# One oldest-first pool of eight PSUM banks in place of two rings of four

## The chip, the cores and the metric

The kernel runs on one Trainium2 chip, on all 8 of its cores. Each core takes one batch element (4,096 tokens of 1,024 numbers) through the whole layer; the cores exchange nothing. The time is device microseconds of the slowest core.

A core has five instruction streams that run each in its own order and meet only at semaphores: TensorE (PE in the rows, its weight loads PEld), VectorE (DVE), ScalarE (ACT), GpSimd (POOL) and SyncE (SP). TensorE writes its results to PSUM, which has eight parts, called banks here, each 128 partitions by 512 float32. VectorE and ScalarE read the banks and free them.

## The reference

```python
n = rms_norm(h, norm_mix)
h = h + token_mixers(n, ...)            # A) gated linear recurrence, forward + backward, in chunks of 64
                                        # B) attention in a window of |i-j| <= 128, rotary, sink logits
                                        # sigmoid(gate_r)*y_rec + sigmoid(gate_a)*y_att, then @ w_out
n = rms_norm(h, norm_mem)
h = h + memory_cross_attention(n, rms_norm(mem), ...)      # 4 heads, 256 memory rows
n = rms_norm(h, norm_ffn)
u, g = split(n @ w_up, 2)               # D_FF = 2816
h = h + (silu(conv3(g)) * u) @ w_down
return rms_norm(h, final_norm)
```

## The kernel before

The sequence is cut into eight tiles of 512 tokens. In a first pass (u = 0 to 7, from the last tile to the first) the kernel runs the backward recurrence and stores what the second pass needs to HBM. In the second pass tile ti does the forward recurrence (u = 8 + ti), the window attention, the gates, the merge and the output projection, then memory attention; into it are woven the last MLP of the tile before. This text calls the second pass of one ti a **block**: block 0 has no MLP beside it, block ti of 1 to 7 has the 22 up stages `("up", ti-1, jf)` of tile ti-1 and, from block 2 on, the down projection `("dn", ti-2, j)` and the final norm (`fin`) of tile ti-2. After block 7 the MLP of tile 7 stands almost alone: 22 ups in a row and 8 downs.

`stage_order` writes out by hand one list of stages. Each engine's program walks that same list and issues its own part of every stage (`for pos, st in enumerate(order)`), so an engine may be several stages ahead of another but never changes the order. Nothing else schedules. A wait is put ahead of an instruction by `Lane.wait_ge`, and holds up all that stands behind it on that engine.

A **group** is one accumulation of matmuls into one bank, such as the eight of `project`. Ahead of its first matmul a group calls `take`, which gives it a bank and makes TensorE wait until the last reader of that bank's former content has counted its semaphore. The backward pass and the MLP (recurrence outputs of u < 8, `pu`, `pg`, `dn`, the final norm's sum) draw on ring "Y", banks 0 to 3 in turn; all else on ring "X", banks 4 to 7 in turn. There are 1,926 groups.

The stages that the text speaks of, with the names in the rows:

- `("up", ti, jf)`: TensorE makes `pu` and `pg` (8 matmuls each, L421). ScalarE copies edges and starts the convolution (L924 to L926), VectorE ends it (L1247, L1249, L1251). Only in the *next* up stage (or `uf` after the last) ScalarE writes the tanh back into the `pg` bank (`gate`, L910) and VectorE multiplies (`product`, L1233 to L1236, writes `XF`, counts `s_si` for `pg` and `s_fx` for `pu`). A weight slot of ring B holds one up.
- `("at", ti, k, kvh)`: window attention of block a = 4 ti + k, key head kvh: `po` (probabilities by values, L579) of block a-1, scores `sc` (L588) of block a, and for kvh = 1 the transposes `oT` (L596) of block a-2. VectorE divides `po` (L1145 to L1150, writes `oatok`, counts `s_od`); `oT` needs that for its own block.
- `("sc", u, p)`: one pair of chunks of the recurrence: outputs `o` (L514, L521) of pair p-1, scores `A` (L535), two state updates `Up` (L547).
- `gr`, `og1`, `og2`: the recurrence's gate, norm and product; the last (L1171, counts `s_og`) is what `yr` needs.
- `("m", ti, j)`: two gates `gr_`, `ga_` (8 matmuls each) and two branch projections `yr`, `ya` (4 each).
- `finM`, `nmM`: sums of squares of a norm (L431) and, on ScalarE, its root (L750, L752); `nmN` on VectorE scales (L984).
- `("mh", ti, h)`: a head of memory attention.

Of the kernel before, what the change touches and what calls it, by code (L numbers as in the profile page):

```python
# [21 lines left out]
JF = DFF // 128  # L22
# [212 lines left out]
def build_program(SEQ):  # L235
# [157 lines left out]
    def pe_program():  # L393
        pe = Lane(nc.tensor)
        PE = nc.tensor
        at = {"pos": 0, "X": 0, "Y": 0}
        bank_free = {}

        def take(ring, key, sem, n):
            b = (4 if ring == "X" else 0) + at[ring] % 4  # L400
            at[ring] += 1
            if b in bank_free:
                pe.wait_ge(*bank_free[b])
            bank_free[b] = (sem, n)
            bank_of[key] = b
            return PS[b]
# [26 lines left out]
        def fz(u):  # L433
# [4 lines left out]
            for hd in range(4):  # L438
# [54 lines left out]
        def kT(u):  # L493
# [3 lines left out]
            for half in range(2):  # L497
                ps = take("X", ("kT", u, half), S("ktok"), 2 * u + half + 1)
# [25 lines left out]
        def sc(u, p):  # L524
# [26 lines left out]
        def q(ti, half):  # L551
            for j in (2 * half, 2 * half + 1):
                r = 8 + 4 * ti + j
                w = weights("A", f"q{j}", S("qa"), 2 * r + 2)
                for i in range(2):
                    ps = take("X", ("r", r, i), S("rt"), 2 * r + i + 1)
                    project(ps, w, i * 1024, lambda k: nA[:, k, :]).then_inc(S("qa"), 1)

        def gr(ti):
            for hd in range(4):  # L560
                if hd % 2 == 0:
                    w = weights("A", f"gr{hd // 2}", S("gr"), 4 * ti + hd + 2)
                ps = take("X", ("gr", ti, hd), S("sgr"), 4 * ti + hd + 1)
                project(ps, w, hd % 2 * 1024, lambda k: nA[:, k, :]).then_inc(S("gr"), 1)

        def att(ti, k, kvh):
            rows = slice(64 * kvh, 64 * kvh + 64)
            if 1 <= k <= 4:
                a = 4 * ti + k - 1
                po = take("X", ("po", a, kvh), S("od"), 3 * (2 * a + kvh) + 3)  # L570
# [11 lines left out]
            if k <= 3:  # L582
# [24 lines left out]
        def m(ti, j):  # L607
# [4 lines left out]
            ps = take("X", ("gr_", e), S("sgg"), 2 * e + 1)  # L612
# [3 lines left out]
            ps = take("X", ("ga_", e), S("sgg"), 2 * e + 2)  # L616
# [978 lines left out]
```

## Time and profile before

| what | value |
|---|---|
| time, median of 3 runs | 3202.66 us (3185.78 to 3213.31) |
| the profiled execution's own time | 3198.98 us |
| its span, slowest core (core 7) | 3197.4 us |
| spans of the eight cores | 3162.3 to 3197.4 us |
| PE busy / weight loads | 80% / 36% of the span |
| DVE / ACT / POOL busy | 54% / 41% (ACT 1329.3 us) / 2% |
| granted TensorE clock, mean of core 7 | 0.901 of full speed |
| DMA | 438.79 MB, 137 GB/s on the mean |

The rows below are all of core 7, and of one execution; its sum is made against 3198.98 us. The share of busy time is a mean over stages with different limits, and a busy PE at a lower clock does less. Of a wait the profile names what ended it last.

### The profile page before, as it was taken

What the parts mean: (1) busy time and instruction counts of PE and PEld (TensorE: products, weight loads), DVE (VectorE), ACT (ScalarE), POOL (GpSimd) and SP (SyncE); (2) the same over time, 40 slices, a digit from 0 to 9 for tenths busy, and PEclk for the clock granted to TensorE, in tenths of its full rate; (3) what the DMA queues carried; (4) which work ended last, traced back from release to release, by engine and by line L of the source; (5) the groups of instructions that cost most, each with busy time, mean ns of one, the idle gap of its engine ahead of it and who ended that gap; (6) DMA issues with size and microseconds to landing.
All of it is one profiled execution on the core that took longest, in us unless ns stands there. A gap on an engine that the chain in (4) does not pass through costs nothing.

```text
span 3197.4 us, 42366 instructions; the slowest of 8 cores (3162.3 to 3197.4 us)
## 1 busy us (share of the span) xinstructions
PE 2567.2 (80%) x13252; PEld 1166.5 (36%) x13252; DVE 1742.4 (54%) x3104; ACT 1329.3 (42%) x2307; POOL 72.9 (2%) x136
## 2 busy tenths in 40 slices
PE   3667767368779988998899799979997999789774
PEld 1333334123334443443344334434343444334332
DVE  1665665443555465565556555565555656555451
ACT  2555564333443534444344525352534353434221
POOL 0000000000000000000000000000000000000000
PEclk9877878579789999998999899989998999899997
DMA  7768759894334435543644364427442743363434
GB/s 177 143 142 159 156 123 191 136 141 137 106 104 139 139 118 156 160 139 105 163 140 138 99 177 134 150 85 186 137 138 78 204 139 119 91 179 90 119 107 145
DMA packets 120118, 438.79 MB, mean 137 GB/s; under 512 B 11968, under 2 KB 14304, under 8 KB 113248
## 3 DMA queue, kind: packets, MB, share of 16 engines
q1 hardware_dynamic: 97888, 330.32, 34.9%
q0 software_dynamic: 22016, 105.76, 18.1%
q8 instruction: 116, 1.90, 0.2%
q14 instruction: 98, 0.80, 0.1%
HBM read 430.18 MB, written 82.35 MB: 160 GB/s over the span
## 4 chain that ended last, share of the span: by engine, by line
PE 57%; DVE 15%; DMA 12%; ACT 9%; issue 7%; DVEq 1%; ACTq 0%; SPq 0%; POOL 0%; POOLq 0%
PE ps L421 42%; PE ps L692 9%; DMA sb_WR<-wscr 7%; DVE sb_cF L1233 1%; DVE sb_Vs L1112 1%; DMA sb_par<-par 1%; DVE sb_XF L1236 1%; DVE sb_nA L984 1%; DMA obscr<-sb_cF 1%; ACT ps L910 1%; PE ps L431 1%; DMA sb_oatok<-pos 1%; DVE sb_BQ L1035 1%; ACT L910 1%; DVE sb_cF L1249 1%
## 5 line engine op out<-in xcount | busy, mean ns | idle before, releaser
L421 PE MATMUL ps<-sb_nF,sb_WR 128*128 128x512 bf16 x3136 | 780.0, 404 | 135.4 <-DVE sb_XF L1236 119.4
L421 PE MATMUL ps<-sb_nA,sb_WR 128*128 128x512 bf16 x2880 | 690.5, 395 | 62.9 <-DMA sb_WR<-wscr 38.9
L421 PEld LDWEIGHTS ps<-sb_nF,sb_WR 128*128 128x128 bf16 x3136 | 316.2, 103 | 571.8 <-issue 265.3
L421 PEld LDWEIGHTS ps<-sb_nA,sb_WR 128*128 128x128 bf16 x2880 | 288.3, 101 | 444.9 <-issue 139.7
L421 PE MATMUL ps<-sb_XA,sb_WR 128*128 128x512 bf16 x1536 | 352.3, 383 | 8.8 <-DVE sb_XA L1171 4.0
L692 PE MATMUL ps<-sb_XF,sb_WR 128*128 128x512 bf16 x1408 | 317.5, 382 | 30.4 <-DVE sb_XF L1236 15.7
L1233 DVE SCALAR_TENSOR_TENSOR sb_cF<-ps,sb_cF 128x512 f32<-128x512 f32 x176 | 121.1, 688 | 246.0 <-ACT ps L910 246.0
L421 PEld LDWEIGHTS ps<-sb_XA,sb_WR 128*128 128x128 bf16 x1536 | 151.5, 99 | 196.2 <-issue 21.2
L692 PEld LDWEIGHTS ps<-sb_XF,sb_WR 128*128 128x128 bf16 x1408 | 134.4, 98 | 205.2 <-issue 53.6
L859 ACT ACTIVATE sb_PT<-ps 128x512 bf16<-128x512 f32 x188 | 98.8, 600 | 257.5 <-PE ps L588 257.1
L924 ACT COPY sb_ucar<-ps 128x1 f32<-128x1 f32 x176 | 27.8, 158 | 404.6 <-PE ps L421 401.1
L1181 DVE SCALAR_TENSOR_TENSOR sb_MG<-sb_MG,ps 128x512 f32<-128x512 f32 x128 | 87.2, 687 | 171.1 <-PE ps L421 171.1
L834 ACT CAST sb_S<-sb_Vs 128x512 bf16<-128x512 f32 x126 | 77.6, 616 | 242.8 <-DVE sb_Vs L1112 242.8
L881 ACT ACTIVATE sb_MG<-ps 128x512 f32<-128x512 f32 x128 | 76.3, 597 | 235.7 <-PE ps L421 235.7
L742 ACT ACTIVATE sb_LF<-sb_hT 128x512 bf16<-128x512 f32 (+1 forms) x200 | 111.7, 611 | 107.8 <-DVE sb_hT L1263 40.6
L910 ACT ACTIVATE ps<-sb_cF 128x512 f32<-128x512 f32 x176 | 105.3, 598 | 116.4 <-DVE sb_cF L1251 115.7
L1249 DVE SCALAR_TENSOR_TENSOR sb_cF<-ps,sb_cwh,sb_cF 128x511 f32<-128x511 f32 x176 | 131.9, 750 | 19.6 <-DVE sb_cF L1247 0.9
L1251 DVE SCALAR_TENSOR_TENSOR sb_cF<-ps,sb_cwh,sb_cF 128x510 f32<-128x510 f32 x176 | 131.7, 748 | 18.9
L926 ACT ACTIVATE sb_cF<-ps,sb_cwh 128x512 f32<-128x512 f32 x176 | 139.7, 794 | 0.2
L1263 DVE TENSOR_TENSOR sb_hT<-sb_hT,ps 128x512 f32<-128x512 f32 x64 | 43.9, 686 | 152.0 <-PE ps L692 152.0
L1236 DVE TENSOR_TENSOR sb_XF<-sb_cF,ps 128x511 bf16<-128x511 f32 x176 | 119.7, 680 | 0.2 <-issue 0.2
L1247 DVE TENSOR_TENSOR sb_cF<-sb_cF,sb_bnd 128x2 f32<-128x2 f32 x176 | 27.8, 158 | 160.4 <-ACT sb_cF L926 160.4
(192 smaller groups left out, 2873.7 us busy)
## 6 DMA issues: line engine op xcount, KB each, us to landing
sb_WR<-wscr SPq DMA_DIRECT2D x531, 512.0 KB, 3.8
wscr<-wall POOLq DMA_DIRECT2D x32, 1024.0 KB, 20.6
sb_hT<-x SPq DMA_DIRECT2D x8, 2048.0 KB, 30.3
sb_hT<-x POOLq DMA_DIRECT2D x7, 2048.0 KB, 14.5
out<-sb_hT POOLq DMA_DIRECT2D x6, 2048.0 KB, 20.0
obscr<-sb_cF SPq DMA_DIRECT2D x32, 256.0 KB, 10.9
sb_nA<-ntscr POOLq DMA_DIRECT2D x8, 1024.0 KB, 6.6
sb_BQ<-obscr POOLq DMA_DIRECT2D x8, 1024.0 KB, 6.9
```

Source lines behind the costliest of these rows:

```text
L421: mm = PE.matmul(ps[:, 0:N], w[:, o + k * 128:o + k * 128 + 128], rhs(k), start=(k == 0), stop=(k == nk - 1))
L692: mm = PE.matmul(ps[:, 0:N], dnw["w"][:, f % 16 * 128:f % 16 * 128 + 128], rhs(k), start=(k == 0), stop=(k == JF - 1))
L742: act(squares_home(kind, k)[:, 0:N], src[:, k, c0:c0 + N], AF.Square).then_inc(S("sq"), 1)
L834: copy(S16[:, n % 2], Vs[:, :, :]).then_inc(S("s16"), 1)
L859: act(PT[:, kvh * 3 + s, :], PS[bank_of["sc", a, kvh, s]][:, :], AF.Exp, scale=0.125).then_inc(S("pexp"), 1)
L910: act(PS[bank_of["pg", i]][:, :], cF[:, i % 3, :], AF.Tanh).then_inc(S("gt"), 1)
L926: act(cF[:, i % 3, :], pg[:, :], AF.Identity, scale=cwh[:, 44 + jf:45 + jf], bias=cwh[:, 66 + jf:67 + jf]).then_inc(S("c0"), 1)
L1181: stt(t, t, 1.0, PS[bank_of[y, e]][:, :], ALU.add, ALU.mult).then_inc(S("mg"), 1)
L1233: stt(cc, PS[bank_of["pg", i]][:, :], 1.0, cc, ALU.add, ALU.mult).then_inc(S("si"), 1)
L1236: tt(XF[:, jf, 1:T], cc[:, 1:T], PS[bank_of["pu", i]][:, 0:T - 1], ALU.mult).then_inc(S("fx"), 1)
L1249: stt(cc[:, 1:T], pg[:, 0:T - 1], cwh[:, 22 + jf:23 + jf], cc[:, 1:T], ALU.mult, ALU.add).then_inc(S("cv"), 1)
L1251: stt(cc[:, 2:T], pg[:, 0:T - 2], cwh[:, jf:jf + 1], cc[:, 2:T], ALU.mult, ALU.add).then_inc(S("cv"), 1)
```

## The change

`take` no longer has rings. It looks at all eight banks and gives the one whose last reader has the lowest position in the list of stages; among equals the one that was taken first. For each bank it keeps that position, the running number, and the semaphore and count to wait for. The position is that of the stage that takes the bank, but for `pu` and `pg`, whose last reader stands in the next up stage or in `uf`; `up` looks that up in `where`. Order, number and operands of all instructions stay: only the bank that a group writes to (and its readers read), and with it the semaphore that TensorE waits for, is another.

```diff
-        at = {"pos": 0, "X": 0, "Y": 0}
+        at = {"pos": 0, "taken": 0}
         bank_free = {}
 
-        def take(ring, key, sem, n):
-            b = (4 if ring == "X" else 0) + at[ring] % 4
-            at[ring] += 1
+        def take(key, sem, n, last=None):
+            b = min(range(8), key=lambda i: bank_free.get(i, (-1, 0))[0:2])
+            assert bank_free.get(b, (-1, 0))[0] <= at["pos"], (key, bank_free)
             if b in bank_free:
-                pe.wait_ge(*bank_free[b])
-            bank_free[b] = (sem, n)
+                pe.wait_ge(*bank_free[b][2:])
+            at["taken"] += 1
+            bank_free[b] = (at["pos"] if last is None else last, at["taken"], sem, n)
             bank_of[key] = b
             return PS[b]
...
         def up(ti, jf):
             i = JF * ti + jf
             w = weights("B", f"up{jf}", S("pg"), i + 1)
-            ps = take("Y", ("pu", i), S("fx"), i + 1)
+            last = where[("up", ti, jf + 1) if jf + 1 < JF else ("uf", ti)]
+            ps = take(("pu", i), S("fx"), i + 1, last)
             project(ps, w, 0, lambda k: nF[:, k, :], q=nq("nf", ti)).then_inc(S("pu"), 1)
-            ps = take("Y", ("pg", i), S("si"), i + 1)
+            ps = take(("pg", i), S("si"), i + 1, last)
```

All other calls of `take` only lose their ring. The two places below show TensorE's instructions, the bank as ps0 to ps7 and the semaphores that the instruction waits for.

The first place is TensorE in block 3, stages `("at", 3, 3, 1)` and `("sc", 11, 3)`: `po` of block 14 (L579), three scores (L588), `oT` of block 13 (L596), `o` (first L514, in the changed kernel L515), `A` (L535) and two `Up` (L547). Before:

```order
L579 MATMUL ps7<-sb_Vw,sb_PT 128x65 [waits s_osum,s_pt]
...
L588 MATMUL ps4<-sb_XA,sb_KTw 128x512 [waits s_atm]
L588 MATMUL ps5<-sb_XA,sb_KTw 128x512 [waits s_U]
L588 MATMUL ps6<-sb_XA,sb_KTw 128x512 [waits s_U]
L596 MATMUL ps7<-sb_conb,sb_oatok 128x128 [waits s_od]
...
L514 MATMUL ps4<-sb_ATm,sb_vtok 128x128 [waits s_pexp]
...
L535 MATMUL ps5<-sb_XA 128x128 [waits s_pexp]
...
L547 MATMUL ps6<-sb_vtok,sb_ktok 128x128 [waits s_pexp]
...
L547 MATMUL ps7<-sb_vtok,sb_ktok 128x128 [waits s_oac]
```

In the changed kernel:

```order
L579 MATMUL ps0<-sb_Vw,sb_PT 128x65 [waits s_osum,s_pt]
...
L588 MATMUL ps6<-sb_XA,sb_KTw 128x512 [waits s_atm]
L588 MATMUL ps2<-sb_XA,sb_KTw 128x512 [waits s_U]
L588 MATMUL ps7<-sb_XA,sb_KTw 128x512 [waits s_U]
L596 MATMUL ps3<-sb_conb,sb_oatok 128x128 [waits s_fx]
...
L515 MATMUL ps1<-sb_ATm,sb_vtok 128x128 [waits s_si]
...
L535 MATMUL ps0<-sb_XA 128x128 [waits s_od]
...
L547 MATMUL ps6<-sb_vtok,sb_ktok 128x128 [waits s_pexp]
...
L547 MATMUL ps2<-sb_vtok,sb_ktok 128x128 [waits s_pexp]
```

`oT` no longer takes the bank of the `po` four groups ahead of it (`s_od`) but that of the `pu` of up 0 (`s_fx`; its product is in stage up 1); it is `A` now that takes the bank of that `po`.

The second place is TensorE in block 3 from `("up", 2, 4)` to `("up", 2, 5)`: `pu`, `pg`, then `gr_`, `ga_`, `yr`, `ya` of `("m", 3, 0)`, the final norm's sum (L431, in the changed kernel L432), `pu`, `pg`. Before:

```order
L421 MATMUL ps1<-sb_nF,sb_WR 128x512 [waits s_rB1,s_fx]
...
L421 MATMUL ps2<-sb_nF,sb_WR 128x512 [waits s_si]
...
L421 MATMUL ps5<-sb_nA,sb_WR 128x512 [waits s_rA0,s_ogs]
...
L421 MATMUL ps6<-sb_nA,sb_WR 128x512 [waits s_ogs]
...
L421 MATMUL ps7<-sb_XA,sb_WR 128x512 [waits s_rA1,s_ogs,s_og]
...
L421 MATMUL ps4<-sb_XA,sb_WR 128x512 [waits s_ogs]
...
L431 MATMUL ps3<-sb_LF,sb_conb 128x512 [waits s_fx,s_sq]
...
L421 MATMUL ps0<-sb_nF,sb_WR 128x512 [waits s_rB2,s_si]
...
L421 MATMUL ps1<-sb_nF,sb_WR 128x512 [waits s_fx]
```

In the changed kernel:

```order
L422 MATMUL ps2<-sb_nF,sb_WR 128x512 [waits s_rB1,s_ogs]
...
L422 MATMUL ps5<-sb_nF,sb_WR 128x512 [waits s_ogs]
...
L422 MATMUL ps4<-sb_nA,sb_WR 128x512 [waits s_rA0,s_ogs]
...
L422 MATMUL ps1<-sb_nA,sb_WR 128x512 [waits s_ogs]
...
L422 MATMUL ps7<-sb_XA,sb_WR 128x512 [waits s_rA1,s_fx,s_og]
...
L422 MATMUL ps3<-sb_XA,sb_WR 128x512 [waits s_si]
...
L432 MATMUL ps0<-sb_LF,sb_conb 128x512 [waits s_fx,s_sq]
...
L422 MATMUL ps6<-sb_nF,sb_WR 128x512 [waits s_rB2,s_si]
...
L422 MATMUL ps4<-sb_nF,sb_WR 128x512 [waits s_sgg]
```

`pu` of up 4 waited for the product of up 2 (`s_fx`), which VectorE does in stage up 3, and waits now for a read of `og1` (`s_ogs`). The final norm's sum of squares moved ring Y on by one, so that `pg` of up 5 waited for the product of up 4 (`s_fx`), which VectorE does only in stage up 5 itself; it waits now for the gate `gr_` that ScalarE read in `("m", 3, 0)` (`s_sgg`). `yr` waited for a read of `og1` and waits now for the product of up 2, beside its own wait for the last product of `og2` (`s_og`).

## Rows read from the trace of the kernel before

**Rows 1.** The page, busy time of each engine over the span.
```profile
PE 2567.2 (80%) x13252; PEld 1166.5 (36%) x13252; DVE 1742.4 (54%) x3104; ACT 1329.3 (42%) x2307; POOL 72.9 (2%) x136
```
**Rows 2.** Waits, all engines: who waited for whom, us in total, times, longest.
```profile
PE ps L421 <- DVE sb_XF L1236: 119.4, 50, 5.1
...
PE ps L514 <- ACT sb_cF L839: 100.0, 16, 11.6
...
PE ps L421 <- DMA sb_WR<-wscr: 44.1, 11, 10.1
...
DVE sb_TH L1090 <- DMA sb_BQ<-obscr: 27.1, 1, 27.1
...
PE ps L579 <- DVE sb_TH L1090: 26.9, 1, 26.9
```
**Rows 3.** Timeline, PE in block 3: start, us, what; in brackets idle before, releaser.
```profile
1479.37 0.26 PE L514 MATMUL ps<-sb_ATm,sb_vtok 128*128 128x128 bf16 x1 [4.08 <-DVE sb_oatok L1150]
...
1491.81 0.58 PE L596 MATMUL ps<-sb_conb,sb_oatok 128*128 128x128 bf16 x4 [4.52 <-DVE sb_oatok L1150]
...
1494.19 8.64 PE L421 MATMUL ps<-sb_nA,sb_WR 128*128 128x512 bf16 x32
...
1511.62 0.58 PE L596 MATMUL ps<-sb_conb,sb_oatok 128*128 128x128 bf16 x4 [3.92 <-DVE sb_oatok L1150]
...
1522.69 6.29 PE L421 MATMUL ps<-sb_nF,sb_WR 128*128 128x512 bf16 x16 [4.98 <-DVE sb_XF L1236]
...
1532.27 1.89 PE L421 MATMUL ps<-sb_XA,sb_WR 128*128 128x512 bf16 x8
...
1542.44 3.24 PE L421 MATMUL ps<-sb_nF,sb_WR 128*128 128x512 bf16 x8 [4.83 <-DVE sb_XF L1236]
```
**Rows 4.** Timeline, DVE in the same stretch.
```profile
1478.80 0.42 DVE L1150 TENSOR_TENSOR sb_oatok<-ps,sb_dsm 128x256 bf16<-128x256 f32 x1 [0.17 <-DVE sb_dsm L1147]
...
1488.32 0.68 DVE L1236 TENSOR_TENSOR sb_XF<-sb_cF,ps 128x511 bf16<-128x511 f32 x1
...
1491.23 0.42 DVE L1150 TENSOR_TENSOR sb_oatok<-ps,sb_dsm 128x256 bf16<-128x256 f32 x1
...
1524.23 2.73 DVE L1171 SCALAR_TENSOR_TENSOR sb_XA<-sb_TH,sb_sm,sb_XA 128x512 bf16<-128x512 f32 x4
```
**Rows 5.** Windows of block 3: PE, PEld, DVE, ACT, POOL busy; PEclk; DMA.
```profile
1522.70:1529.00 6.30, 6.30 (x17) 2.25 (x18) 5.50 (x9) 3.28 (x7) 0.00 (x0) 0.57 0.01 3
...
1545.60:1559.30 13.70, 13.70 (x65) 6.17 (x64) 10.46 (x18) 4.69 (x11) 0.71 (x1) 1.00 0.55 157
```
**Rows 6.** Timeline, PE, later in block 3 and early in block 4.
```profile
1635.03 6.43 PE L421 MATMUL ps<-sb_nF,sb_WR 128*128 128x512 bf16 x16 [3.11 <-DVE sb_XF L1236]
...
1772.85 0.38 PE L535 MATMUL ps<-sb_XA 128*128 128x128 bf16 x4 [0.89 <-DVE sb_oatok L1150]
```
**Rows 7.** Timeline, DVE, memory attention of block 3.
```profile
1636.58 5.38 DVE L984 SCALAR_TENSOR_TENSOR sb_nA<-sb_hT,sb_par,sb_RS 128x512 bf16<-128x512 f32 x8
...
1685.98 1.29 DVE L1205 TENSOR_TENSOR sb_XA<-ps,sb_MG 128x512 bf16<-128x512 f32 x2 [0.18 <-ACT sb_MG L905]
```
**Rows 8.** Timeline, ACT in the backward pass.
```profile
340.81 0.62 ACT L834 CAST sb_S<-sb_Vs 128x512 bf16<-128x512 f32 x1 [1.11 <-DVE sb_Vs L1112]
...
341.34 0.58 ACT L839 COPY sb_cF<-ps 128x512 f32<-128x512 f32 x1
```
**Rows 9.** Timeline, PE, the last tile's MLP.
```profile
3006.08 7.03 PE L421 MATMUL ps<-sb_nF,sb_WR 128*128 128x512 bf16 x24 [4.83 <-DVE sb_XF L1236]
```
**Rows 10.** Timeline, DVE, the last tile's MLP.
```profile
3010.74 0.16 DVE L1247 TENSOR_TENSOR sb_cF<-sb_cF,sb_bnd 128x2 f32<-128x2 f32 x1 [4.81 <-ACT sb_cF L926]
...
3021.97 0.68 DVE L1233 SCALAR_TENSOR_TENSOR sb_cF<-ps,sb_cF 128x512 f32<-128x512 f32 x1
...
3026.09 0.69 DVE L1233 SCALAR_TENSOR_TENSOR sb_cF<-ps,sb_cF 128x512 f32<-128x512 f32 x1 [0.80 <-ACT ps L910]
...
3103.88 0.69 DVE L1233 SCALAR_TENSOR_TENSOR sb_cF<-ps,sb_cF 128x512 f32<-128x512 f32 x1 [0.80 <-ACT ps L910]
```

More of the change, by code:

```diff
@@ L426, in norm_M @@
             N = MEM if kind == "nk" else 1 if kind == "ep" else T
-            ps = take("Y" if kind in ("fin", "ep") else "X", ("ms", q), S("rs"), 2 * q + 1)
+            ps = take(("ms", q), S("rs"), 2 * q + 1)
             pe.wait_ge(S("conb"), 16)
@@ L444, in fz @@
                     o, n, q = hd % 2 * 1024, nA, None
-                ps = take("X", ("fz", u, hd), S("th"), 4 * u + hd + 1)
+                ps = take(("fz", u, hd), S("th"), 4 * u + hd + 1)
                 project(ps, w, o, lambda k: n[:, k, :], q=q).then_inc(S("fz"), 1)
@@ L458, in ir @@
             for blk in range(4):
-                ps = take("X", ("ir", u, blk), S("vt"), 4 * u + blk + 1)
+                ps = take(("ir", u, blk), S("vt"), 4 * u + blk + 1)
                 for k in range(KC):
@@ L481, in mk @@
             pe.wait_ge(S("nrm"), 8 * nq("nk", 0) + 8)
-            ps = take("X", ("mk", i), S("mkc"), i + 1)
+            ps = take(("mk", i), S("mkc"), i + 1)
             for b in range(2):
@@ L497, in kT @@
             for half in range(2):
-                ps = take("X", ("kT", u, half), S("ktok"), 2 * u + half + 1)
+                ps = take(("kT", u, half), S("ktok"), 2 * u + half + 1)
                 psb = ps[:, :].bitcast(BF16)
@@ L508, in scan_out @@
             o_done = (S("obc"), 4 * u + p + 1) if u < 8 else (S("osum"), 4 * (u - 8) + p + 1)
-            pso = take("Y" if u < 8 else "X", ("o", u, p), *o_done)
+            pso = take(("o", u, p), *o_done)
             pe.wait_ge(S("atm"), 4 * u + p + 1)
@@ L528, in sc @@
                 return
-            ring = "Y" if u < 8 else "X"
             pi, kq, v = pair_of(u, p), scan_home(u), vt_home(u)
-            psA = take(ring, ("A", u, p), S("atm"), 4 * u + p + 1)
+            psA = take(("A", u, p), S("atm"), 4 * u + p + 1)
             pe.wait_ge(S("qt"), 4 * u + 4)
@@ L544, in sc @@
                 p0 = 64 * (chunk_of(u, ci) % 2)
-                psU = take(ring, ("Up", n), S("U"), n + 1)
+                psU = take(("Up", n), S("U"), n + 1)
                 for hd in range(4):
@@ L555, in q @@
                 for i in range(2):
-                    ps = take("X", ("r", r, i), S("rt"), 2 * r + i + 1)
+                    ps = take(("r", r, i), S("rt"), 2 * r + i + 1)
                     project(ps, w, i * 1024, lambda k: nA[:, k, :]).then_inc(S("qa"), 1)
@@ L569, in att @@
                 a = 4 * ti + k - 1
-                po = take("X", ("po", a, kvh), S("od"), 3 * (2 * a + kvh) + 3)
+                po = take(("po", a, kvh), S("od"), 3 * (2 * a + kvh) + 3)
                 pe.wait_ge(S("vwld"), 16 * (ti + 1))
@@ L591, in att @@
                 a = 4 * ti + k - 2
-                ps = take("X", ("oT", a), S("oac"), a + 1)
+                ps = take(("oT", a), S("oac"), a + 1)
                 psb = ps[:, :].bitcast(BF16)
@@ L600, in og1 @@
             for p in range(4):
-                ps = take("X", ("ogm", ti, p), S("ogs"), 5 * ti + p + 1)
+                ps = take(("ogm", ti, p), S("ogs"), 5 * ti + p + 1)
                 pe.wait_ge(S("ogq"), 4 * ti + p + 1)
@@ L611, in m @@
             wg = mg["a"] if j % 2 == 0 else mg["b"]
-            ps = take("X", ("gr_", e), S("sgg"), 2 * e + 1)
+            ps = take(("gr_", e), S("sgg"), 2 * e + 1)
             project(ps, wg, j % 2 * 1024, lambda k: nA[:, k, :]).then_inc(S("mgr"), 1)
@@ L648, in mh @@
                 for mc in range(2):
-                    ps = take("X", ("mss", e, mc), S("mp"), 2 * e + mc + 1)
+                    ps = take(("mss", e, mc), S("mp"), 2 * e + mc + 1)
                     for dc in range(2):
@@ L654, in mh @@
                 e, g = 4 * ti + h - 1, h - 1
-                ps = take("X", ("md", e), S("mrd"), e + 1)
+                ps = take(("md", e), S("mrd"), e + 1)
                 for mc in range(2):
@@ L660, in mh @@
                 for dc in range(2):
-                    ps = take("X", ("mv", e, dc), S("om"), 2 * e + dc + 1)
+                    ps = take(("mv", e, dc), S("om"), 2 * e + dc + 1)
                     for mc in range(2):
@@ L685, in down @@
         def down(tj, j, rhs, N, stage):
-            ps = take("Y", ("dn", 8 * tj + j), S("h3"), 8 * tj + j + 1)
+            ps = take(("dn", 8 * tj + j), S("h3"), 8 * tj + j + 1)
             for k in range(JF):
```

22 lines of the change are left out of this document (11 added, 11 removed).

## The prediction

> **What bounds the kernel now.** I read the page's busy times first: TensorE is the busiest engine at 80% [rows 1], so on the mean it is the one whose idle time and clock count. Then the waits of all engines, where the reader is to see how much of TensorE's idle time ends with a reader of PSUM [rows 2]. The largest line, a projection (L421) that waits for VectorE's product (L1236), is 119.4 us in 50 waits, and no projection of an up reads that product: what it waits for is the bank. The line L514 (`o`) behind ScalarE's copy L839 is 100.0 us in 16 waits, all in the backward pass. Against these stands the line behind DMA, 44.1 us, which no bank can change. Last I read block 3 as the pattern of blocks 2 to 7, on TensorE [rows 3] and VectorE [rows 4], with two windows for the clock [rows 5].
>
> The windows show why a short wait costs more than its length. From 1522.70, right behind an idle 4.98 us, 16 matmuls of 512 columns take 6.29 us, 0.39 each, and the window's granted clock is 0.57, near the lower level (1.2 GHz). In 1545.60 to 1559.30, with no idle time, the clock is 1.00 (2.4 GHz) and 65 matmuls take 13.70 us, 0.21 each [rows 3, 5].
>
> **The change, part by part.** No instruction is added or removed on any engine, and none is moved past another; what changes is which reader TensorE waits for. So each term is a wait that goes, less what is late next.
>
> *Step A, attention and merge, block 3.* In order of time:
> - `o` of pair 1 waited 4.08 at 1479.37, behind L1150, which ends at 1478.80 + 0.42 = 1479.22 [rows 3, 4]. Its new bank is that of an earlier state update and free, so it starts 4 earlier; but the first `Up`, two groups on, takes the bank of that same `po` and waits for the same L1150. What follows gains about 1. `oT` at 1491.81 waited 4.52; the L1150 that it takes its bank from begins at 1491.23 and ends at 1491.65 [rows 3, 4]. Now it waits for the product of up 0, which ends at 1488.32 + 0.68 = 1489.00 [rows 4]. That is 2.7 earlier; but `A`, two groups on, now takes the bank that is free at 1491.65. So `gr` starts only about 2 earlier.
> - `gr` is 32 matmuls in 8.64 [rows 3]; at the pace of the full clock 32 x 0.21 = 6.7. Another 2.
> - `oT` of block 15 waits 3.92 at 1511.62 for L1150 [rows 3], and there it is the transposed data itself that it needs. That wait stays; only as far as VectorE comes to this division earlier, because `gr` ends about 4 earlier, do og1 and og2 behind it move. I take 3 (between 0, where the divisions keep their time, and 5).
> - up 4 waited 4.98 for the product of up 2, then ran at half clock for 6.29. `yr` needs only og2, which VectorE ends at 1524.23 + 2.73 = 1526.96, and started at 1532.27, 5.3 later [rows 3, 4]. With the bank free, up 4 and both gates stand ahead of og2's end, and it is `yr` that waits for og2, some 2.7 us. The 5.3 comes off whole.
> - `pg` of up 5 waited 4.83 and ran 8 matmuls in 3.24 [rows 3]; at 0.21 each these are 1.7. Now it waits for a gate that ScalarE read one stage earlier. Gain 4.8 + 1.5 = 6.3.
>
> Sum of A: 3 + 5.3 + 6.3 = 14.6; I take 14, with 8 (the last term and 2 of the others) and 16 (5 for the first) as ends.
>
> *Step B, memory norm.* up 14 waited 3.11 [rows 6]. Next comes the query projection, whose input VectorE scales from 1636.58 to 1641.96, while up 14 ends at 1635.03 + 6.43 = 1641.46 [rows 6, 7]. Earlier ups only wait there: 1 us, not 3.
>
> *Step C, memory attention.* The output projection needs the multiplication L1205 at 1685.98, which waits 0.18 for ScalarE [rows 7]; banks don't move it: 0.
>
> *Step D, short waits* of `A` and its like for L1150, 0.89 at block 4 [rows 6], and two or three like it in a block: 2.
>
> *Blocks 2 to 7:* 6 x (14 + 1 + 2) = 102. *Block 1* has ups but no final norm, so the shift of ring Y by that norm is not there: A without its last term, 14 - 6 = 8, and D's 2: 10. *Block 0:* the wait of 26.9 at L579 is for a bank whose reader L1090 itself waited 27.1 for DMA [rows 2]. Another bank may be free, but the data that VectorE wants still arrives when it does: 3, between 0 and 10.
>
> *Tail, the last tile's ups.* Here too the norm's sum has moved ring Y on by one, so that `pg` of an up waits for the product of the up just ahead: 4.83 on TensorE [rows 9], and VectorE idles 4.81 at 3010.74 [rows 10]. From 3021.97 to 3103.88 products follow at 81.9 us in 17 periods, 4.82 each; the first period, in which the ring is not at its limit yet, is 3026.09 - 3021.97 = 4.12 [rows 10]. At that pace 17 periods are 70.0 us: 12 less, and the first stall of 4.8: 17. ScalarE and VectorE must keep 4.12; if they only keep the mean of the two, it is 11.
>
> *Backward pass.* All 16 waits of 100.0 us [rows 2] end with the copy L839, 0.58 long; but the cast L834 of the state, which `o` itself reads, ends at 341.34, just where that copy starts [rows 8]. With the bank free `o` still waits for the cast: at most 16 x 0.58 = 9.3 comes off. The chain there runs through VectorE and ScalarE, so I take 0 (0 to 9).
>
> Sum: 102 + 10 + 3 + 17 + 0 = 132. Against the profiled execution, 3198.98 - 132 = 3067. That execution lies 3.7 below the median of 3202.66. With A at 16 in seven blocks (14 more), block 0 at 10 and the backward pass at 9 the sum is 132 + 14 + 7 + 9 = 162: 3037. With A at 8 in seven blocks and the tail at 11 it is 132 - 42 - 6 = 84: 3115.
>
> **The rivals.**
> 1. *VectorE and ScalarE take back all but the last stall.* If og2 is not early, or its inputs are later because the woven ups now run ahead of the attention, A is 8, B 0, D 1: 6 x 9 + block 1's 3 + tail 11 = 68, 3131. For it: the 3.92 at `oT` is a true dependency [rows 3]. Against: og2 ends 5.3 ahead of `yr` [rows 3, 4].
> 2. *The weights become the wait.* A TensorE that runs ahead asks for slots sooner. DMA waits are 11 now, the longest 10.1 [rows 2]; if each of 7 blocks met 6 us more, 42 of the 132 go: 3109. Against: in the dense window DMA is at 0.55 [rows 5].
> 3. *Nothing moves.* If the bank stands only beside the true limits in most places, 3199. For it: the backward pass and step C are so. The Trainium skill, "TensorE: Matmul & The Clock Gate", section "HAM oscillation — how this bites in real kernels", tells of a kernel of few rows in which PSUM double-buffering on top of a better loop order brought nothing further, 126.6 to 125.5 us; by that outcome the sum here would be about 0. Against: `yr` and `pg`, above, whose inputs are there 5.3 and 4.83 earlier [rows 3, 4]. That the pool does not do what it says I exclude: the instructions of the second place wait for other semaphores.
> 4. *Slower: the ups lose their own ring.* With rings an up waits only for an up two stages back. In the pool an up can get a bank whose reader is in the stage just before it, on VectorE, while two ups' banks are kept until the next up. Nine ups in each of 7 blocks stand among attention and memory attention, 63; if each waited as `pg` did, 4.83 [rows 3], it would be 304 more: 3199 + 304 - 132 = 3371. It decides when more than 132 / 4.83 = 27 of the 63 wait so. Against: such a reader is a copy or a division right behind its matmul (0.42 and 0.58 [rows 4, 8]), not a product that waits for the next up stage.
>
> **How the numbers follow.** Chances: forecast 0.60; rival 1 0.18; rival 2 0.10; rival 3 0.08; rival 4 0.04. The likeliest is 3067. A range of 3030 to 3140 holds the forecast's ends (3037 and 3115) and rivals 1 and 2, and leaves out rivals 3 and 4 and the edges. Faster by over 1% (32 us, about what a measurement of this kernel can tell from no change): 0.60 + 0.18 + 0.10 = 0.88; within 1% 0.08; slower 0.04.
>
> **What the profile of the changed kernel would show.** Right: L421 behind L1236 falls from 119.4 to under 30 us; in step A `yr` waits some 2.7 for L1171 in each block; `oT` of block 15 still waits for L1150, not less than 3.92; `A` waits for L1150 in place of the earlier `oT`; products in the tail are 4.12 apart; the backward pass keeps its 100 us at L514, then behind the cast; the mean granted clock is above 0.901. Wrong: L421 behind DMA well above 44.1 (rival 2), ups that wait for readers of attention (rival 4), or blocks less than 10 us shorter with the stalls gone (rival 1).

## The result, and the profile after

| | before | after |
|---|---|---|
| ratio, after to before | | 0.9676 (95%: 0.962 to 0.9733) |
| profiled execution | 3198.98 us | 3109.47 us |
| span, slowest core | 3197.4 us (core 7) | 3107.9 us (core 1) |
| span of core 7, its mean granted clock | 3197.4 us, 0.901 | 3086.5 us, 0.905 |

The change is 3.2% faster, 86 to 122 us of 3203 by the interval. 3067 was forecast; the ratio puts the median at 3099, in the range of 3030 to 3140, and the gain at 104 us where 132 were forecast. Executions in which one die ran slowly are left out of all ratios, and so are cores 2 and 3 of e7's profile, which ran slowly, of the table below.

Waits of TensorE on core 7 after (who waited for whom, us in total, times, longest; L421 of before is L422 here, L514 and L521 are L515 and L522, lines of VectorE and ScalarE are one higher, and L535, L547 and L596 are as before):

```profile
PE ps L515 <- DVE sb_ATm L1098: 60.0, 10, 23.7
PE ps L522 <- ACT sb_S L835: 59.7, 39, 3.0
...
PE ps L422 <- DMA sb_WR<-wscr: 38.1, 9, 9.4
PE ps L422 <- DVE sb_nA L985: 33.3, 33, 3.8
PE ps L596 <- DVE sb_oatok L1151: 30.9, 8, 4.2
PE ps L547 <- DVE sb_oatok L1151: 27.6, 8, 4.0
...
PE ps L422 <- DVE sb_XA L1172: 20.0, 8, 6.5
...
PE ps L535 <- DVE sb_oatok L1151: 10.2, 6, 1.8
...
PE ps L422 <- DVE sb_XF L1237: 4.5, 1, 4.5
```

Against [rows 2]: projections behind a product fell from 119.4 to 4.5 us. Those behind DMA did not rise on this core (44.1 to 38.1). The backward pass keeps its waits under other names: `o` no longer waits there 100.0 us for the copy, but 36 for the masked scores and 53 for the cast of the state. (The longest wait of the first line, 23.7, is in block 0, where 26.9 stood at L579.) `yr` waits behind og2 for 20.0 us in 8 waits: one of 6.5 in block 0, where it was 4.0 before, and seven new ones of 1.1 to 2.3, 1.9 each. Projections behind the scaling of a norm rose from 16.1 to 33.3 us.

The attention and merge of block 3 after, TensorE:

```profile
1455.84 0.71 PE L547 MATMUL ps<-sb_vtok,sb_ktok 64*128 64x128 bf16 x8 [3.98 <-DVE sb_oatok L1151]
...
1464.85 0.38 PE L596 MATMUL ps<-sb_conb,sb_oatok 128*128 128x128 bf16 x4 [2.35 <-DVE sb_XF L1237]
...
1467.51 0.58 PE L535 MATMUL ps<-sb_XA 128*128 128x128 bf16 x4 [1.66 <-DVE sb_oatok L1151]
...
1468.57 9.12 PE L422 MATMUL ps<-sb_nA,sb_WR 128*128 128x512 bf16 x32
...
1486.47 0.58 PE L596 MATMUL ps<-sb_conb,sb_oatok 128*128 128x128 bf16 x4 [3.92 <-DVE sb_oatok L1151]
...
1496.09 3.62 PE L422 MATMUL ps<-sb_nA,sb_WR 128*128 128x512 bf16 x16
1501.96 1.89 PE L422 MATMUL ps<-sb_XA,sb_WR 128*128 128x512 bf16 x8 [2.26 <-DVE sb_XA L1172]
1503.68 1.89 PE L432 MATMUL ps<-sb_LF,sb_conb 128*128 128x512 bf16 x8
1505.41 3.62 PE L422 MATMUL ps<-sb_nF,sb_WR 128*128 128x512 bf16 x16
```

Against [rows 3]: up 4 and the gates run without a gap, `yr` waits 2.26 for og2 and `pg` of up 5 waits for nothing (16 matmuls of up 5 in 3.62). But the bank of a division still holds TensorE: the first `Up` waits 3.98 where `o` waited 4.08, and `A` 1.66 behind `oT`'s 2.35. `gr`, which comes next, takes 9.12 for its 32 matmuls, no less than the 8.64 of before. `oT` of block 15 waits 3.92, to the digit as before.

To see where the time went on all cores, I took, for each core with a complete record, the time from the first matmul of one stage to that of another, the median of these cores, and the sum over blocks 1 to 7. The first column is a single stretch, from the start of the span to the first `at` of block 1; the memory norm's begins with its sum of squares (`nmM`). The tail is from the eighth down of tile 6 to the first of tile 7. Before, and the difference to before in every kernel (us):

| | start to block 1 | first `at` to og1 | og1 to up 6 | up 6 to `wo` | memory norm to up 16 | up 16 to next `dn` | tail |
|---|---|---|---|---|---|---|---|
| before | 837.7 | 547.6 | 258.1 | 337.6 | 219.5 | 389.6 | 129.2 |
| the change | -1.0 | -18.9 | -69.5 | -10.0 | +11.7 | +0.5 | -19.1 |
| e1_sum_on_x | -1.5 | +2.0 | -37.4 | -16.6 | -0.2 | 0.0 | -1.5 |
| e9_tail_pool | -3.7 | -3.0 | -1.0 | -15.0 | -0.2 | +0.1 | -19.1 |
| e6_mlp_own | -6.4 | -24.9 | -48.0 | -6.0 | -0.2 | +41.1 | -1.5 |
| e7_rest_own | +7.8 | +0.8 | -64.3 | -18.2 | +12.1 | +0.8 | -19.1 |
| e2_hold14 | -10.9 | -26.2 | -68.6 | -20.6 | -0.2 | +0.6 | -19.1 |
| e3_up15_first | -9.5 | -22.5 | -67.8 | -10.2 | -22.9 | +0.5 | -19.1 |
| e4_norm_first | -10.9 | -25.9 | -68.7 | -13.5 | -35.2 | +0.6 | -19.1 |
| e8_po_late | -11.2 | -35.6 | -69.5 | -12.9 | +10.9 | +0.6 | -19.1 |
| e10_both | -11.3 | -36.9 | -67.0 | -0.1 | -35.2 | +0.5 | -19.1 |
| e11_before_norm | -4.7 | -2.3 | +0.3 | -21.0 | +22.1 | -0.1 | -1.6 |

How far a column moves without an edit in it shows its own spread. "Up 6 to `wo`" gives 0 to -21 whatever the kernel, -15.0 to -21.0 in three kernels (e1, e9, e11) whose edit lies elsewhere: the stretch in which waits for weights fall, and none of its differences is read here. "Start to block 1" is spread over 19 us in the same way. "First `at` to og1" spreads over some 5 to 7 us, the other columns over 1 to 3. (Between `wo` and the norm's sum the change takes off another 3.6; the downs between two blocks don't move.)

So the change won in three places (19, 70 and 19 us) and lost 12 in a fourth, behind the memory norm, where 1 us a block was forecast as a gain.

### The profile page after: what moved, and what is told of

Same layout as the page of the kernel before. It is cut to its first block, busy times and chain, and to the rows that moved or that the text cites. A ratio compares the mean times of both kernels' runs of the same rounds, so it can differ in the third digit from the quotient of the medians.

```text
span 3107.9 us, 42365 instructions; the slowest of 8 cores (3076.1 to 3107.9 us)
## 1 busy us (share of the span) xinstructions
PE 2555.7 (82%) x13252; PEld 1161.0 (37%) x13252; DVE 1734.9 (56%) x3104; ACT 1321.7 (43%) x2307; POOL 72.9 (2%) x136
## 4 chain that ended last, share of the span: by engine, by line
PE 55%; DVE 16%; DMA 11%; ACT 10%; issue 8%; DVEq 1%; ACTq 0%; SPq 0%; POOL 0%; POOLq 0%
PE ps L422 41%; PE ps L693 9%; DMA sb_WR<-wscr 8%; DVE sb_Vs L1113 1%; DVE sb_cF L1250 1%; DMA sb_par<-par 1%; DVE sb_cF L1234 1%; PE ps L432 1%; DMA obscr<-sb_cF 1%; DVE sb_XF L1237 1%; ACT ps L911 1%; DVE sb_BQ L1036 1%; ACT L911 1%; ACT L904 1%; PE ps L588 1%
## 5 line engine op out<-in xcount | busy, mean ns | idle before, releaser
L422 PE MATMUL ps<-sb_nA,sb_WR 128*128 128x512 bf16 x2880 | 717.6, 403 | 89.3 <-DMA sb_WR<-wscr 48.1
L422 PE MATMUL ps<-sb_nF,sb_WR 128*128 128x512 bf16 x3136 | 746.0, 394 | 22.2 <-DVE sb_nF L985 9.8
L422 PEld LDWEIGHTS ps<-sb_nA,sb_WR 128*128 128x128 bf16 x2880 | 291.0, 102 | 494.2 <-issue 199.5
L422 PEld LDWEIGHTS ps<-sb_nF,sb_WR 128*128 128x128 bf16 x3136 | 313.8, 101 | 427.9 <-issue 89.6
L422 PE MATMUL ps<-sb_XA,sb_WR 128*128 128x512 bf16 x1536 | 352.5, 383 | 32.0 <-DVE sb_XA L1172 18.1
L422 PEld LDWEIGHTS ps<-sb_XA,sb_WR 128*128 128x128 bf16 x1536 | 150.7, 99 | 223.1 <-issue 50.5
L1252 DVE SCALAR_TENSOR_TENSOR sb_cF<-ps,sb_cwh,sb_cF 128x510 f32<-128x510 f32 x176 | 131.6, 748 | 18.9
L1113 DVE TENSOR_TENSOR sb_Vs<-sb_U,sb_gam 128x512 f32<-128x512 f32 x126 | 86.5, 686 | 47.5 <-ACT sb_S L835 39.1
```

The lines of the kernel that those rows point to most:

```text
L422: mm = PE.matmul(ps[:, 0:N], w[:, o + k * 128:o + k * 128 + 128], rhs(k), start=(k == 0), stop=(k == nk - 1))
L1113: tt(Vs[:, :, :], U[:, :, :], gam[:, u % 2, :, c:c + 1].to_broadcast([128, 4, 128]), ALU.mult).then_inc(S("V"), 1)
L1252: stt(cc[:, 2:T], pg[:, 0:T - 2], cwh[:, jf:jf + 1], cc[:, 2:T], ALU.mult, ALU.add).then_inc(S("cv"), 1)
```

## Experiments

### The last stall and the tail: shifted ring or depth

**e1_sum_on_x**: the rings of before, only the norm's sum moved to ring X.

```diff
-            ps = take("Y" if kind in ("fin", "ep") else "X", ("ms", q), S("rs"), 2 * q + 1)
+            ps = take("X", ("ms", q), S("rs"), 2 * q + 1)
```

> The two rings of four as before; only the sum of squares of the final norm (and the two last sums of the tail) takes its bank from ring X, so ring Y is no longer moved on by one. If a stall of pg is given back whole, as the prediction's third term and the tail say: each of blocks 2 to 7 is about 5 us shorter between the gates and up 6, the tail about 17 us; together 45 to 55 us, a ratio of 0.983 to 0.986, while up 4 still waits about 5 us. If another wait takes its place in the blocks (up 6 behind a product two stages back): little more than the tail, 17 to 25 us, 0.992 to 0.995.

Measured: ratio 0.9862 (0.9784 to 0.9941). From og1 to up 6 it is 37.4 us shorter, 6.2 in each of six blocks: `pg`'s stall and the clock behind it came back whole. The tail stayed, 1.5 us. The products of its last tile's MLP (VectorE, core 7; the first and the last of 18, and three in a row):

```profile
2956.95 0.68 DVE L1233 SCALAR_TENSOR_TENSOR sb_cF<-ps,sb_cF 128x512 f32<-128x512 f32 x1
...
2993.27 0.69 DVE L1233 SCALAR_TENSOR_TENSOR sb_cF<-ps,sb_cF 128x512 f32<-128x512 f32 x1 [0.80 <-ACT ps L910]
...
2998.51 0.69 DVE L1233 SCALAR_TENSOR_TENSOR sb_cF<-ps,sb_cF 128x512 f32<-128x512 f32 x1 [1.09 <-ACT ps L910]
...
3002.64 0.69 DVE L1233 SCALAR_TENSOR_TENSOR sb_cF<-ps,sb_cF 128x512 f32<-128x512 f32 x1 [0.81 <-ACT ps L910]
...
3038.97 0.69 DVE L1233 SCALAR_TENSOR_TENSOR sb_cF<-ps,sb_cF 128x512 f32<-128x512 f32 x1 [0.80 <-ACT ps L910]
```

The 17 periods are 82.0 us, as they were 81.9 in [rows 10]; a period of 4.13 is followed by a longer one. In the changed kernel (VectorE, core 7; the first and the last of 18, and the ends of eight periods between):

```profile
2917.05 0.69 DVE L1234 SCALAR_TENSOR_TENSOR sb_cF<-ps,sb_cF 128x512 f32<-128x512 f32 x1
...
2953.68 0.69 DVE L1234 SCALAR_TENSOR_TENSOR sb_cF<-ps,sb_cF 128x512 f32<-128x512 f32 x1 [1.08 <-ACT ps L911]
...
2986.76 0.69 DVE L1234 SCALAR_TENSOR_TENSOR sb_cF<-ps,sb_cF 128x512 f32<-128x512 f32 x1 [0.80 <-ACT ps L911]
...
2990.90 0.69 DVE L1234 SCALAR_TENSOR_TENSOR sb_cF<-ps,sb_cF 128x512 f32<-128x512 f32 x1 [0.80 <-ACT ps L911]
```

Here the 17 are 73.85, and eight in a row 33.08, 4.135 each; on this core one of the others is 7.41, behind weights that TensorE waited 8.42 for. So the shift of the ring is the price of `pg` in the blocks, but not of the tail.

**e9_tail_pool**: the rings through all blocks, the pool of eight by rank from the last block's end on.

```diff
-            b = min(range(8), key=lambda i: bank_free.get(i, (-1, 0))[0:2])
+            if at["pos"] < where["uf", NT - 2]:
+                r = "Y" if mlp else "X"
+                b = (0 if mlp else 4) + at.get(r, 0) % 4
+                at[r] = at.get(r, 0) + 1
+            else:
+                b = min(range(8), key=lambda i: bank_free.get(i, (-1, 0))[0:2])
```

(`mlp` is true for the groups that drew on ring Y.)

> The two rings of four as before through all blocks; from the last block's end on (the eight downs of tile 6, the MLP of tile 7 and the last norms) the pool of eight by rank. The kernel with the norm's sum on ring X left the tail as long as before, so its price is not the shifted ring. If it is the depth (two ups in four banks): the blocks are as before, products in the tail follow at 4.13 us in place of 4.82, and the tail is about 17 us shorter, a ratio of 0.994 to 0.995. If the tail gained because TensorE came into it further ahead: nothing, 1.00.

Measured: ratio 0.9894 (0.9803 to 0.9984). The tail is 19.1 us shorter, exactly as in the changed kernel, and nothing but the stretch of the weights moved elsewhere. That it is the depth, four ups in eight banks in place of two in four, and not the choice by rank, shows in e6 below: four banks by rank leave the tail at -1.5. With the pool TensorE is done with the ups early and waits 13.0 us for the last product, 5.6 before: the tail now goes at the pace at which ScalarE and VectorE make the products.

### Which side of the pool gains

**e6_mlp_own** binds the groups of ring Y to banks 0 to 3 and lets all others take any; **e7_rest_own** binds the others to banks 4 to 7 and lets the MLP take any. Both choose by rank.

```diff
-            b = min(range(8), key=lambda i: bank_free.get(i, (-1, 0))[0:2])
+            b = min(range(4) if mlp else range(8), key=lambda i: bank_free.get(i, (-1, 0))[0:2])   # e6
+            b = min(range(8) if mlp else range(4, 8), key=lambda i: bank_free.get(i, (-1, 0))[0:2])   # e7
```

> The changed kernel, but the backward recurrence and the MLP (with the final norm's sum) are bound to banks 0 to 3, by rank; all other groups take any of the eight by rank. If the terms add up as the trace of the changed kernel reads (about 2 us a block before og1 from the attention's side, about 6 from up 4 to yr, about 5 from pg of up 5, 17 in the tail): the attention's 2 and pg's 5 stay and up 4 waits again; 6 x 7 + 17 = about 59 us, a ratio near 0.982. If the attention's groups are what gains: near the changed kernel's 0.968.

> The other half: the MLP's groups take any of the eight by rank, all others are bound to banks 4 to 7 by rank. If the terms add up: up 4 is no longer late and pg neither, 6 x 11 + 6 for block 1 + 17, less what the memory norm loses (about 2 a block) = 75 to 85 us, a ratio of 0.974 to 0.977; the waits for the division ahead of the first o and oT are back at about 4 us each. If the attention's groups carry the gain: 0.982 or above.

Measured: e6 0.9908 (0.9857 to 0.9959), e7 0.9841 (0.9755 to 0.9927). With the MLP free (e7) the merge and the tail gain nearly as in the change (-64.3, -19.1), the attention nothing (+0.8; TensorE waits for the division as before, 62.0 us at `oT` and 27.0 at `o` on core 7), and the loss at the memory norm is there whole (+12.1). With the 3.6 ahead of the norm that is 74 us, just under the 75 to 85 of the first reading; the ratio says less, with an interval that reaches to 0.9755. With the others free (e6) the attention gains 24.9, the merge 48.0 (both sides together gain 69.5 there, so these two don't add), and the tail 1.5, where the first reading had 17.

What neither expectation had is the 41.1 us that e6 loses in memory attention, 5.9 a block. TensorE there in block 3 of e6, core 7 (L423 is a projection, L1207 the division of memory attention's values):

```profile
1645.03 3.61 PE L423 MATMUL ps<-sb_nF,sb_WR 128*128 128x512 bf16 x16 [1.65 <-ACT sb_MG L905]
...
1654.85 1.89 PE L423 MATMUL ps<-sb_nF,sb_WR 128*128 128x512 bf16 x8 [2.32 <-DVE sb_XA L1207]
...
1662.94 3.08 PE L423 MATMUL ps<-sb_nF,sb_WR 128*128 128x512 bf16 x8 [2.32 <-DVE sb_XA L1207]
```

Ups wait for readers of the stage just ahead, 2.32 us each. This is the mechanism of the prediction's fourth rival; it costs where ups are bound to four banks that others may take. In the change, where they can look elsewhere, this column is +0.5.

### Where the memory norm lost

TensorE in block 3 of the changed kernel, from the norm's sum (L432) on (x32 is ups 13 and 14, then comes the query projection), and VectorE's scaling:

```profile
1587.92 1.89 PE L432 MATMUL ps<-sb_LF,sb_conb 128*128 128x512 bf16 x8
1589.65 7.07 PE L422 MATMUL ps<-sb_nF,sb_WR 128*128 128x512 bf16 x32
1598.81 0.39 PE L422 MATMUL ps<-sb_nA,sb_WR 128*128 128x512 bf16 x1 [2.09 <-DVE sb_nA L985]
1599.47 10.71 PE L422 MATMUL ps<-sb_nA,sb_WR 128*128 128x512 bf16 x31 [0.27 <-DVE sb_nA L985]
```

```profile
1597.92 5.38 DVE L985 SCALAR_TENSOR_TENSOR sb_nA<-sb_hT,sb_par,sb_RS 128x512 bf16<-128x512 f32 x8
```

The norm's sum in the kernel before:

```profile
1626.58 1.89 PE L431 MATMUL ps<-sb_LF,sb_conb 128*128 128x512 bf16 x8
```

And the windows of the projection's first half, changed kernel and, below, the kernel before (columns as in [rows 5]):

```profile
1599.47:1610.02 10.55, 10.08 (x32) 3.42 (x32) 6.76 (x12) 1.80 (x4) 0.00 (x0) 0.70 0.21 60
```

```profile
1641.31:1648.21 6.90, 6.90 (x33) 3.13 (x32) 3.58 (x7) 2.66 (x6) 0.00 (x0) 1.00 0.51 153
```

The scaling sets the pace: it starts 10.0 us behind the norm's sum in both kernels (1636.58 in [rows 7] behind 1626.58; 1597.92 behind 1587.92). Before, TensorE waited 3.11 ahead of up 14 [rows 6], ran up 14 at a granted clock of 0.55 (1635.03 to 1641.46) while VectorE scaled, and then did the projection at a granted clock of 1.00. After, up 14 is done early, TensorE waits 2.09 with nothing left to do, goes at VectorE's pace, and the clock in the projection is 0.70. Over all cores and blocks, the first 8 matmuls of the projection take 5.0 us, and the ninth starts 15.9 us behind the norm's sum, against 15.7 before (medians): what VectorE delivers comes no earlier. The other 24, which wait for nothing, take 5.7 to 7.3, before always 5.2: that is the loss.

**e2_hold14** puts the wait back, in the changed kernel:

```diff
             w = weights("B", f"up{jf}", S("pg"), i + 1)
+            if jf == 14 and ti < NT - 1:
+                pe.wait_ge(S("fx"), i - 1)
```

> The changed kernel, but up 14 of each woven MLP waits again for the product of up 12, as its bank made it before. If the missing 1 us of step B and the further 1.8 us lost there come from the clock (TensorE idles ahead of the query projection instead of ahead of up 14, and the last 24 matmuls of the projection's first half run below full clock): each of seven blocks is 1.8 us shorter than in the changed kernel, about 12 us, ratio about 0.964; these 24 matmuls take 5.2 us again in place of 5.7 to 7.3. If the prediction's step B is right that up 14's head start is worth about 1 us: 7 us or more slower than the changed kernel, ratio about 0.970 or above.

Measured: ratio 0.9592 (0.9506 to 0.9678). The column is back at -0.2: 11.9 us less than in the change, and the 24 matmuls take 5.2 us again in every block; over the 32 of block 3 on core 7 (1586.68 to 1593.90) the granted clock is 1.00 again. Its waits, core 7:

```profile
PE ps L422 <- DVE sb_XF L1239: 31.5, 17, 4.4
...
PE ps L422 <- DVE sb_nA L987: 13.8, 11, 3.8
```

Waits for a product rose from 4.5 to 31.5 us and those for the scaling fell from 33.3 to 13.8: 7.5 us more of waiting in all, and 12 us less time. (The rest of the difference in the ratio, 0.9592 to 0.9676, lies in the three columns that spread by themselves, the attention's among them.)

**e3_up15_first** gives TensorE another up ahead of the projection, **e4_norm_first** lets VectorE scale ahead of up 13's part, both in the changed kernel; **e11_before_norm** is e4's edit on the rings of before.

```diff
-("nmM", ti), "U", ("nmN", ti), "U", ("mq", ti, 0), "U", ("mq", ti, 1),
+("nmM", ti), "U", ("nmN", ti), "U", "U", ("mq", ti, 0), ("mq", ti, 1),      # e3
+("nmM", ti), ("nmN", ti), "U", "U", ("mq", ti, 0), "U", ("mq", ti, 1),      # e4, e11
```

> The changed kernel with up 15 ahead of the first half of the query projection of memory attention, so that TensorE has an up to do while VectorE scales the norm. If the projection waits for VectorE's scaling alone: from the norm's sum to up 16 it is about 20.8 us in place of 26.2, 5 us in each of seven blocks, 35 us against the changed kernel, ratio near 0.957. If ScalarE or VectorE take it back in memory attention, whose work starts earlier: 0 to 10 us, 0.965 to 0.968.

> The changed kernel with the scaling of the memory norm ahead of up 13's part on VectorE and ScalarE, so that it starts when its root is there (about 5 us earlier) instead of behind the product of up 12 and the convolution of up 13. If that queue on VectorE is what the projection waits for: from the norm's sum to up 15 about 16 us in place of 22.7, 6 us in each of seven blocks, 45 us against the changed kernel, ratio near 0.954. If the ups' banks then come free later and TensorE waits for them instead: 0 to 15 us, 0.963 to 0.968.

> The two rings of four as before, and only the scaling of the memory norm ahead of up 13's part. If that edit needs the banks: up 14 waits for the product of up 12, which now stands behind the scaling on VectorE, and from the norm's sum to up 16 it is 31.3 us or up to 2 more in each of seven blocks, ratio 1.000 to 1.005. If the edit is worth the same without the pool: 26.3 us there, 35 us less in all, ratio 0.989.

Measured: e3 0.9488 (0.9396 to 0.958), e4 0.9428 (0.9333 to 0.9523), e11 1.0038 (1.0014 to 1.0063). The column is 34.6 and 46.9 us shorter than in the change (35 and 45 in the first readings), 4.9 and 6.7 a block, and memory attention behind it takes nothing back. In e4, block 3, core 7, TensorE runs from the sum through both ups and the projection without a gap:

```profile
1570.59 1.89 PE L432 MATMUL ps<-sb_LF,sb_conb 128*128 128x512 bf16 x8
1572.32 7.07 PE L422 MATMUL ps<-sb_nF,sb_WR 128*128 128x512 bf16 x32
1579.23 7.29 PE L422 MATMUL ps<-sb_nA,sb_WR 128*128 128x512 bf16 x32
```

On the rings the same edit costs 22.1 us, 3.2 a block, where the first reading had at most 2. There up 14 needs the bank of up 12, whose product now stands behind the scaling on VectorE (e11, block 3, core 7):

```profile
1609.71 3.62 PE L421 MATMUL ps<-sb_nF,sb_WR 128*128 128x512 bf16 x16
1619.81 5.00 PE L421 MATMUL ps<-sb_nF,sb_WR 128*128 128x512 bf16 x16 [6.48 <-DVE sb_XF L1236]
1624.65 7.07 PE L421 MATMUL ps<-sb_nA,sb_WR 128*128 128x512 bf16 x32
```

The wait that was 3.11 is 6.48. The order of the scaling and the depth of the banks belong together.

### The division's bank

**e8_po_late**, the changed kernel, ranks the bank of `po` four stages later, so that `Up` and `A` look elsewhere.

```diff
-                po = take(("po", a, kvh), S("od"), 3 * (2 * a + kvh) + 3)
+                po = take(("po", a, kvh), S("od"), 3 * (2 * a + kvh) + 3, at["pos"] + 4)
```

> The changed kernel, but the bank of po is ranked four stages later, so that the state update and the scores' matrix behind it get other banks than that of the po two or three groups ahead. If the division on VectorE sets the end in the attention whatever TensorE does (why the first term came out at 2 in place of 5): the waits of L547 and L535 for L1151 (27.6 and 10.2 us) go, but the stretch from the first up to og1 keeps its length within 0.5 us a block, ratio 0.966 to 0.970. If these waits hold the stretch back and keep the clock down in gr: 2 to 4 us a block, gr near 6.9 us in place of 8.8, ratio 0.959 to 0.963.

Measured: ratio 0.9563 (0.9413 to 0.9712). TensorE in block 3, core 7 (L587 is a score, the x32 `gr`, L595 `oT` of block 15):

```profile
1452.99 0.58 PE L587 MATMUL ps<-sb_XA,sb_KTw 64*128 64x512 bf16 x1 [3.58 <-DVE sb_XF L1236]
...
1455.88 7.23 PE L421 MATMUL ps<-sb_nA,sb_WR 128*128 128x512 bf16 x32
...
1471.89 0.38 PE L595 MATMUL ps<-sb_conb,sb_oatok 128*128 128x128 bf16 x4 [3.92 <-DVE sb_oatok L1150]
```

The waits of `Up` and `A` for the division are gone, a score now waits 3.58 for up 0's product instead, and `gr` takes 7.23 in place of 9.12. (This is the fastest `gr` of that kernel; the mean over all cores and blocks is 8.1, against 8.9 in the changed kernel and 8.3 before, not the 6.9 of the second reading.) From the first `at` to og1 it is 35.6 us less than before, against 18.9 to 26.2 in the four kernels with the change's own choice there: 9 to 17 us more, 1.3 to 2.4 a block. That reaches only the lower end of the 2 to 4 of the second reading, but it is clearly not within 0.5 of nothing. (The ratio alone would not tell, as its interval holds the change's 0.9676.) `oT` of block 15 waits 3.92 here too.

**e10_both** joins e8 and e4.

> The changed kernel with both: po's bank ranked four stages later, and the scaling of the memory norm ahead of up 13's part. If the two gains lie in different stretches, as their traces say (2.6 us a block ahead of og1, 6.8 us a block behind the norm's sum), they add: about 16 + 48 = 64 us against the changed kernel, a span of 2995 to 3010 us and a ratio of 0.933 to 0.943. If weights or another wait take part of it back: a ratio of 0.943 or above, no better than the norm's edit alone.

Measured: ratio 0.949 (0.945 to 0.953), spans of 3004.5 to 3038.5 us. Both gains are there in their columns (-36.9, -35.2), but the stretch of the weights gives back 13 us against e4: -0.1 where e4 had -13.5. The ratio is no better than e4's alone, as the second reading said; whether the weights wait because TensorE is earlier, or by that column's own spread (0 to -21), stays open. Both e4 (0.9428) and e10 beat the changed kernel; which of them is faster, their intervals don't tell.

## Why the prediction was right or wrong

**What bounds the kernel, and the direction: right.** Bank waits were the idle time that counted, and rivals 3 and 4 did not come (memory attention +0.5). The slow rival's mechanism exists, as e6 shows, only not in this choice of banks. Rival 2 came on single cores at most: projections waited for weights 44.1 us before and 38.1 after on core 7, and over the eight cores 28.5 to 49.7 before and 31.1 to 59.1 after, 39 and 43 on the mean, where the rival had 42 more. Of rival 1 a part came: in the attention the division gave back less than forecast.

**`yr` and `pg`: right.** 5.3 + 6.3 = 11.6 a block were forecast. From og1 to up 6 blocks 2 to 7 became 65.7 us shorter, 10.9 each (block 1 the other 3.8, for 5.3), and `yr` waits 1.9 where 2.7 was said. e1 shows the part of `pg` alone: 6.2 for the 6.3 worked out, which leaves some 4.7 for the 5.3 of `yr`.

**The first term with step D: mis-sized.** 3 + 2 = 5 a block were forecast; the column gives 18.9 us in seven blocks, 2.7 each (up to 3.7 in the kernels that share this choice). That `A` would take the division's bank stood in the prediction. The step that failed is "32 x 0.21 = 6.7. Another 2" for `gr`. Over all cores and blocks `gr` starts 3.2 earlier, where 2 were said, but takes 8.9 on the mean where it took 8.3: waits of 3.98, 2.35 and 1.66 stand ahead of it (block 3). e8, which takes two of them away, brings it to 8.1, so these waits account for the slowing, but not for what is missing to 6.7. That `oT` of block 15 waits 3.92 for its own data held in every kernel.

**Step B: wrong sign.** "Earlier ups only wait there: 1 us, not 3" saw that the scaling ends the wait, but priced TensorE's idle time alone. The idle moved from ahead of up 14 to ahead of the projection, and with it the low clock: +11.7 in the column, less the 3.6 ahead of the norm's sum. With the 6 us forecast as a gain (the sum has the 1 in six blocks) that is 14 of the missing 28. e2 shows the cause: with the wait put back, the loss is gone, and the 24 matmuls are back at 5.2.

**The tail: right in size, wrong in cause.** 17 forecast, 19.1 measured, at 4.135 a product for the 4.12 taken. But "the norm's sum has moved ring Y on by one" is not why: e1 takes the shift away and gains 1.5, and in e9 the pool in the tail alone gains all. The pace of 4.12 was read rightly; that the change would reach it was right for another reason than the one given, and that is luck.

**Backward pass, step C, block 0: right as far as the runs tell.** 0, 0 and 3 were forecast; the waits at `o` changed their names, though only the larger part ends with the cast, the rest with the masked scores, which the prediction did not name. The stretch behind up 16 is +0.5, and the first 837.7 us became 1.0 shorter, less than that column's spread.

Together: forecast 102 + 10 + 17 + 3. On the median core the columns give 110, with 10 of the stretch that spreads by itself: the first term and step B missed some 30 together, and those 10 are no merit of the forecast; the slowest core, which is what is timed, was in this execution one with more waits for weights (core 1: 56.6 us), and its span fell by 89.5.

**Rival 3, that nothing moves: it did not come.** It drew on the Trainium skill, "TensorE: Matmul & The Clock Gate", section "HAM oscillation — how this bites in real kernels", whose kernel got nothing further from PSUM double-buffering. Here bank depth alone gave 19.1 us of the tail (e9), so for this kernel the measurement decides against it; the idle time that the section describes was a wait for DMA, and here it ended with readers of the banks.

## What to carry to other kernels

A wait for a buffer is worth what its stretch says: ask which true limit stands next (here a scaling on VectorE) and whether TensorE comes to it with work in hand; if it only comes there earlier and idles, that can cost more than the wait that was taken away, as it did here through the clock. When buffers no longer bind, look again at the order of the queues that fed them: an edit that cost its stretch 22 us on the rings saved it 47 on the pool. A rank by stages knows the order of readers, not how late one is: a buffer whose reader is slow may be given a later rank by hand (e8).

## What the runs showed of the hardware that was not expected

More waiting can be less time: e2 has 7.5 us more of these waits than the changed kernel and a stretch 12 us shorter, because the idle time lies ahead of 16 matmuls that had time to spare, and the 32 behind run at the upper level. Behind gaps of 2.09 and 0.27 us and 8 matmuls fed one by one, the granted clock of the projection was 0.70 and its 32 matmuls took 11.2 us (1598.81 to 1610.02), the last 24 of all such projections 5.7 to 7.3; behind 16 matmuls without a gap it was 1.00, in 6.90 us, and 5.2 for the 24. The Trainium skill, "TensorE: Matmul & The Clock Gate", section "A second HAM failure mode: psum-queue depth-cycling", tells of the same kind of loss, a kernel that cycles through banks, pauses between groups and pays in throughput for the clock. The two windows agree as to the clock, 0.70 behind the pauses and 1.00 without; that pauses for banks do the same shows in the kernel before, 0.57 behind 4.98 us [rows 3, 5].
